# RMSNorm transposes issued between the projection matmuls of a two-layer encoder, instead of ahead of them

## The chip, the cores and the metric

The kernel runs on all 8 cores of one Trainium2 chip. Each core computes one prompt stream of 2048 frames and four sample streams of 32 frames, so every core has the same work and none waits for another. The metric is the device time of the slowest core, in microseconds (us).

## The reference

For 2176 tokens of width 1024 (17 tiles of 128 tokens), two layers are computed. What matters here is the way from the residual stream `h` to the first matmul behind each normalization:

```
rmsnorm(h, g) = h * rsqrt(mean(h*h) + eps) * g
layer A:  q, k, v = split(rmsnorm(h, g_attn[0]) @ w_a_qkv);  q, k rotated; differential attention
layer B:  k, v = split(rmsnorm(h, g_kv) @ w_kv);  q = rmsnorm(h, g_attn[1]) @ w_b_q;  band attention
each:     h = h + o @ w_o;   h = h + square(relu(rmsnorm(h, g_mlp) @ w_ff1)) @ w_ff2
```

The outputs are the final normalized `h` and the new keys and values.

## The kernel before

`h` stays in SBUF in f32 as 17 tiles. A matmul needs its input with the model width on the partitions, so each normalized tile is transposed into `A` (bf16, 8 x 128 rows, 2176 columns). `norm_to_A` does this for one gain vector: it loads the gain, broadcast to 128 partitions, into `grow`, and then per tile issues one VectorE multiply `h * rstd * grow` into one of two `xn` buffers (L338), eight 128x128 TensorE transposes into a PSUM bank (L346), and one ScalarE copy of the 128x1024 result into `A` (L349). The bank is the first half of one of the two score tiles `PS_S`, alternating. `rstd` is there for all tiles before `norm_to_A` begins.

`norm_to_A` runs five times: before the layer 0 query projection, before each of the two MLPs, before the layer 1 query projection, and behind that one for the shared keys and values.

What follows it:

- Layer 0 query: for each tile, `q_a` does 16 matmuls into a whole `PS_S` tile (L828), two VectorE multiplies out of PSUM (L839, L840), a GpSimd subtract (L841) and a VectorE add (L843) for the rotation; `q_b` of the tile before does eight transposes into one of four `pso` banks (L854) and a ScalarE copy into `B` (L858).
- MLP: the 17 tiles form five blocks (four of 512 columns, the last of 128). For each of four groups of 1024 hidden columns and each block, `up` does 64 matmuls from `A` (L757) into the `pso` banks, with a ScalarE relu (L762) and a GpSimd square (L764) for each eight; `down` does 16 matmuls a tile (L781) into `PS_S` and a VectorE add into `h` (L785). `up` of the next block is issued ahead of `down` of this one. Weights are loaded by GpSimd's DMA queue (`load_w`) at the start of the phase and then a group ahead. In layer 0 `relbias_prep` also writes a 7 MB replicated bias table to DRAM (`rep_scr`): a small load, a VectorE copy (L301) and one DMA on SP's queue.
- Layer 1 query: for each of eight output chunks and each of the five blocks, 8 matmuls (L878) and a ScalarE copy (L882).

The order on each engine is the order in which the program issues its operations: `Sched` appends every operation to its engine's list, with waits on semaphores for what it reads (`reads`), overwrites (`writes`) or shares as a PSUM bank (`excl`). No engine takes a later instruction while an earlier one waits. A phase ends with a barrier over all engines and queues, so loads of a phase are issued after all work of the one before.

Of the kernel before, what the change touches and what calls it, by code (L numbers as in the profile page):

```python
# [10 lines left out]
BF16 = mybir.dt.bfloat16  # L11
AF = mybir.ActivationFunctionType
ALU = mybir.AluOpType
# [4 lines left out]
NT = 17  # L18
# [164 lines left out]
def build_nc():  # L183
# [13 lines left out]
    g_attn_d = din("g_attn", [2, D])  # L197
# [9 lines left out]
    g_mlp_d = din("g_mlp", [2, D])  # L207
# [17 lines left out]
    with ExitStack() as es:  # L225
        S = Sched(nc, es)
# [10 lines left out]
        h = sbuf(es, "h", [128, NT, D], F32)  # L237
        A = sbuf(es, "A", [128, 8, NTOK], BF16)
        cs = sbuf(es, "cs", [128, NT, 64], F32)
        css = sbuf(es, "css", [32, 64], F32)  # L240
        ident = sbuf(es, "ident", [128, 128], BF16)
# [4 lines left out]
        rstd = sbuf(es, "rstd", [128, NT], F32)  # L246
# [6 lines left out]
        PS_S = [psum("pss0", [128, 2, 512], F32), psum("pss1", [128, 2, 512], F32)]  # L253
# [5 lines left out]
        def sbank16(i, b):  # L259
            return PS_S[i][:, b, :].bitcast(BF16)  # L260

        def obank(k):
            return PS_O[:, k, :]

        def KS(i, b):
            return ("S", i, b)

        def KO(k):
            return ("O", k)
# [7 lines left out]
        for t in range(NT):  # L277
# [5 lines left out]
             reads=["lamb"], writes=["lamt0"])  # L283
        S.op("dve", lambda e: e.tensor_tensor(lamt[:, 64:128], lamb[:, 128:192], lamb[:, 192:256], ALU.mult),
             reads=["lamb"], writes=["lamt1"])
# [3 lines left out]
             reads=["lams0", "lams1"], writes=["lams2"])  # L289
        S.op("dve", lambda e: e.tensor_tensor(neglam[:], lams[:, 3:4], lams[:, 2:3], ALU.subtract),  # L290
             reads=["lams2"], writes=["neglam"])
# [36 lines left out]
        def norm_stats():  # L328
# [2 lines left out]
                stats_tile(t)  # L331
            stats_end()

        def norm_to_A(g_ap):
            S.dma("sp", grow[:], g_ap.partition_broadcast(128), writes=["grow"])
            for t in range(NT):
                xb = xn[t % 2]
                S.op("dve", lambda e, t=t, xb=xb: e.scalar_tensor_tensor(xb[:], h[:, t, :], rstd[:, t:t + 1], grow[:],  # L338
                                                                     ALU.mult, ALU.mult),
                     reads=[("h", t), "rstd", "grow"], writes=[("xn", t % 2)])  # L340
                pt = sbank16(t % 2, 0)

                def tr(e, xb=xb, pt=pt):
                    ins = None
                    for kc in range(8):
                        ins = e.transpose(pt[:, kc * 128:(kc + 1) * 128], xb[:, kc * 128:(kc + 1) * 128], ident[:])  # L346
                    return ins
                S.op("pe", tr, reads=[("xn", t % 2), "ident"], excl=[KS(t % 2, 0)])
                S.op("act", lambda e, t=t, pt=pt: e.activation(out=A[:, :, t * 128:(t + 1) * 128],  # L349
                                                               in_=pt.rearrange("p (k c) -> p k c", k=8), func=AF.Copy),  # L350
                     writes=[("A", t)], excl=[KS(t % 2, 0)])

        def Akeys(t0, t1):
            return [("A", t) for t in range(t0, t1)]
# [375 lines left out]
            stats_end()  # L730

        def mlp(l):
            norm_to_A(g_mlp_d[l])
            if l == 0:
                relbias_prep(es_m)
            stats_begin()
            blocks = [(0, 512), (512, 512), (1024, 512), (1536, 512), (2048, 128)]
            wkeys = {}

            def load_group(fg):  # L740
                k1 = load_w(W1b[fg % 2], wff1_d[l][:, fg * 1024:(fg + 1) * 1024], ("W1", fg % 2))
                k2 = load_w(W2b[fg % 2], wff2_d[l][fg * 1024:(fg + 1) * 1024, :], ("W2", fg % 2))
                wkeys[fg] = (k1, k2)

            def up(fg, bi, seq):
                W1 = W1b[fg % 2]
                k1 = wkeys[fg][0]
                c0, n = blocks[bi]
                Hb = H1[seq % 2]
                for fc in range(8):  # L750
                    hb = fc % 4
                    ph = obank(hb)[:, 0:n]

                    def mm(e, fc=fc, ph=ph):
                        ins = None
                        for kc in range(8):
                            ins = e.matmul(ph, W1[:, kc, fc * 128:(fc + 1) * 128], A[:, kc, c0:c0 + n],  # L757
                                           start=(kc == 0), stop=(kc == 7))
                        return ins
                    S.op("pe", mm, reads=Akeys(c0 // 128, (c0 + n) // 128) + k1, excl=[KO(hb)])  # L760
                    rl = RL[fc % 2]
                    S.op("act", lambda e, ph=ph, rl=rl: e.activation(out=rl[:, 0:n], in_=ph, func=AF.Relu),  # L762
                         writes=[("RL", fc % 2)], excl=[KO(hb)])
                    S.op("pool", lambda e, fc=fc, rl=rl: e.tensor_tensor(Hb[:, fc, 0:n], rl[:, 0:n], rl[:, 0:n], ALU.mult),  # L764
                         reads=[("RL", fc % 2)], writes=[("H1", seq % 2, fc)])

            def down(fg, bi, seq):
                W2 = W2b[fg % 2]
                k2 = wkeys[fg][1]
                c0, n = blocks[bi]  # L770
                Hb = H1[seq % 2]
                for tt in range(n // 128):
                    t = c0 // 128 + tt
                    pb = t % 2
                    ps = PS_S[pb]

                    def mm2(e, tt=tt, ps=ps):
                        ins = None
                        for nh in range(2):
                            for fc in range(8):  # L780
                                ins = e.matmul(ps[:, nh, :], Hb[:, fc, tt * 128:(tt + 1) * 128],  # L781
                                               W2[:, fc, nh * 512:(nh + 1) * 512], start=(fc == 0), stop=(fc == 7))
                        return ins
                    S.op("pe", mm2, reads=[("H1", seq % 2, fc) for fc in range(8)] + k2, excl=[KS(pb, 0), KS(pb, 1)])
                    S.op("dve", lambda e, t=t, ps=ps: e.tensor_tensor(h[:, t, :], ps[:].rearrange("p a n -> p (a n)"),  # L785
                                                                  h[:, t, :], ALU.add),
                         reads=[("h", t)], writes=[("h", t)], excl=[KS(pb, 0), KS(pb, 1)])
                    if fg == 3:
                        stats_tile(t)

            work = [(fg, bi) for fg in range(4) for bi in range(len(blocks))]
            load_group(0)
            for i, (fg, bi) in enumerate(work):
                if bi == 1 and fg + 1 < 4:
                    load_group(fg + 1)
                if i == 0:
                    up(fg, bi, i)
                if i + 1 < len(work):
                    up(work[i + 1][0], work[i + 1][1], i + 1)
                down(fg, bi, i)  # L800
            stats_end()

        for layer in range(2):
            with ExitStack() as es_l:
                B = sbuf(es_l, "B%d" % layer, [128, 8, NTOK], BF16)
                with ExitStack() as es_q:
# [4 lines left out]
                    if layer == 0:  # L811
# [2 lines left out]
                        tsq = [sbuf(es_q, "tsq%d" % i, [128, D], F32) for i in range(2)]  # L814
                        qr = [sbuf(es_q, "qr%d" % i, [128, D], BF16) for i in range(2)]
                        wk = load_w(Wq, wqkv_d[:, 0:D], "Wq")
                        norm_to_A(g_attn_d[0])
                        r4 = "p (g c f) -> p g c f"

                        def q_a(t):  # L820
# [25 lines left out]
                        def q_b(t):  # L846
# [4 lines left out]
                            def tr(e):  # L851
                                ins = None
                                for kc in range(8):
# [5 lines left out]
                                                               in_=pt.rearrange("p (k c) -> p k c", k=8), func=AF.Copy),  # L859
                                 writes=[("B", kc, jt) for kc in range(8)], excl=[KO(t % 4)])  # L860
                        for t in range(NT + 1):
                            if t < NT:
                                q_a(t)
                            if t >= 1:
                                q_b(t - 1)
                    else:
                        wk = load_w(Wq, wbq_d, "Wq")
                        norm_to_A(g_attn_d[1])
                        blocks = [(0, 512), (512, 512), (1024, 512), (1536, 512), (2048, 128)]
                        n_ = 0  # L870
                        for c in range(8):
                            for bi, (c0, n) in enumerate(blocks):
                                pk = obank(n_ % 4)[:, 0:n]

                                def mm(e, c=c, c0=c0, n=n, pk=pk):
                                    ins = None
                                    for kc in range(8):
                                        ins = e.matmul(pk, Wq[:, kc, c * 128:(c + 1) * 128], A[:, kc, c0:c0 + n],  # L878
                                                       start=(kc == 0), stop=(kc == 7))
                                    return ins  # L880
                                S.op("pe", mm, reads=Akeys(c0 // 128, (c0 + n) // 128) + wk, excl=[KO(n_ % 4)])
                                S.op("act", lambda e, c=c, c0=c0, n=n, pk=pk: e.activation(out=B[:, c, c0:c0 + n], in_=pk, func=AF.Copy),  # L882
                                     writes=[("B", c, bi)], excl=[KO(n_ % 4)])
                                n_ += 1
# [162 lines left out]
```

How the kernel before makes its waits and increments, by code:

```python
        def emit(e):  # L97
            for s, v in waitl:
                e.wait_ge(s, v)
            fn(e).then_inc(sem, 1)
# [18 lines left out]
        def emit(e):  # L119
            for s, v in waitl:
                e.wait_ge(s, v)
            e.dma_start(out=out, in_=in_).then_inc(sem, 16)
# [18 lines left out]
            def emit(e, mine=mine):  # L141
                for s, v in mine:
                    e.wait_ge(s, v)
```

## Time and profile before

| | |
|---|---|
| median of 3 runs | 3362.86 us (3253.79 to 3450.89) |
| profiled execution, whole | 3243.37 us |
| its span on the slowest core | 3241.8 us (cores: 3204.5 to 3241.8) |
| mean granted TensorE clock | 0.865 to 0.873 of full speed |
| TensorE matmuls busy | 2497.9 us (77%) |
| VectorE busy | 1057.1 us (33%) |
| ScalarE busy | 1272.2 us (39%) |
| GpSimd busy | 795.3 us (25%) |

The span is from the first to the last instruction of a core. A clock of 1.0 is 2.4 GHz and 0.5 is 1.2 GHz. All times below are on the time axis of the slowest core, from the start of its span.

### The profile page before, as it was taken

How to read it: one execution, taken by the hardware profiler on the slowest of the kernel's cores; microseconds unless marked ns; L12 is line 12 of the kernel's file. 1: busy time of each engine (PE TensorE's matmuls, PEld its weight loads, DVE VectorE, ACT ScalarE, POOL GpSimd, SP SyncE). 2: the span in 40 equal slices, each digit the busy share in tenths (PEclk: the TensorE clock that was granted, in tenths of full speed). 3: DMA queues.
4: the chain of work that ended last, by engine and by line, in shares of the span. 5: the costliest groups of instructions: out<-in, count | busy, mean ns of one | idle time of the engine just before them, and what ended most of it. 6: DMA issues, size and time to landing. Idle time of an engine off the chain costs nothing. (4 is left out here: it accounts for less than half of the span.)

```text
span 3241.8 us, 51579 instructions; the slowest of 8 cores (3204.5 to 3241.8 us)
## 1 busy us (share of the span) xinstructions
PE 2497.9 (77%) x15805; PEld 1277.6 (39%) x15984; DVE 1057.1 (33%) x1908; ACT 1272.2 (39%) x2551; POOL 795.3 (25%) x1307
## 2 busy tenths in 40 slices
PE   0867767777777767999997967676677757999994
PEld 0433343343343334444443544443334424444442
DVE  0643433433433424111112243344444423111214
ACT  3335545545545534211123454454555524112131
POOL 0241231331331211432331022212122202333230
PEclk9988978977977977999998867777788778999997
DMA  5031341341341224920201023222322223220203
GB/s 152 1 55 15 47 61 14 48 61 14 48 61 14 42 40 71 131 49 5 53 1 33 7 43 38 34 29 31 38 28 34 30 33 59 52 53 5 48 1 117
DMA packets 235852, 137.73 MB, mean 42 GB/s; under 512 B 160304, under 2 KB 205632, under 8 KB 235584
## 3 DMA queue, kind: packets, MB, share of 16 engines
q0 software_dynamic: 172576, 75.61, 19.2%
q1 hardware_dynamic: 63008, 58.81, 7.2%
q8 instruction: 135, 2.21, 0.3%
q14 instruction: 133, 1.09, 0.1%
HBM read 170.65 MB, written 39.32 MB: 65 GB/s over the span
## 5 line engine op out<-in xcount | busy, mean ns | idle before, releaser
L762 ACT ACTIVATE RL<-pso 128x512 f32<-128x512 f32 (+1 forms) x320 | 170.3, 533 | 647.2 <-PE pso L757 638.7
L785 DVE TENSOR_TENSOR h<-pss,h 128x1024 f32<-128x1024 f32 x136 | 166.5, 1225 | 784.0 <-PE pss L781 784.0
L542 ACT ACTIVATE PT<-pss 128x1024 bf16<-128x1024 f32 (+1 forms) x320 | 283.2, 895 | 163.2 <-PE pss L537 155.9
L552 ACT ACTIVATE PT<-SB 128x1024 bf16<-128x1024 f32 x224 | 176.6, 803 | 163.9 <-DVE SB L549 112.8
L757 PE MATMUL pso<-A,W1b 128*128 128x512 bf16 (+1 forms) x1256 | 237.3, 346 | 3.6 <-ACT RL L762 2.3
L757 PE MATMUL pso<-A,W1a 128*128 128x512 bf16 (+1 forms) x1256 | 238.5, 348 | 1.6 <-issue 0.4
L764 POOL TENSOR_TENSOR H1a<-RL 128x512 bf16<-128x512 f32 (+1 forms) x160 | 145.3, 911 | 328.1 <-ACT RL L762 276.3
L764 POOL TENSOR_TENSOR H1b<-RL 128x512 bf16<-128x512 f32 (+1 forms) x160 | 145.4, 911 | 310.2 <-ACT RL L762 267.6
L385 PE MATMUL pss<-Wkv,A 128*128 128x256 bf16 (+1 forms) x1280 | 182.9, 299 | 29.9 <-DMA Wkv<-w_kv 14.4
L537 PE MATMUL pss<-B,KT 64*128 64x512 bf16 (+3 forms) x944 | 177.4, 378 | 29.7 <-DVE T2a L477 15.2
L470 POOL TENSOR_TENSOR T<-T 128x512 f32<-128x512 f32 (+1 forms) x40 | 46.1, 1153 | 580.6 <-DVE T L468 580.6
L757 PEld LDWEIGHTS pso<-A,W1b 128*128 128x128 bf16 x1280 | 114.9, 98 | 124.7 <-issue 2.9
L757 PEld LDWEIGHTS pso<-A,W1a 128*128 128x128 bf16 x1280 | 115.4, 98 | 123.2 <-issue 3.3
L385 PE MATMUL pso<-Wkv,A 128*128 128x256 bf16 (+1 forms) x1280 | 163.4, 277 | 0.0
L549 DVE SCALAR_TENSOR_TENSOR SB<-pss,G 128x1024 f32<-128x1024 f32 (+3 forms) x152 | 137.0, 912 | 61.0 <-PE pss L537 53.2
L561 PE MATMUL pso<-PT,V 128*128 128x512 bf16 (+3 forms) x296 | 109.2, 369 | 57.1 <-ACT T2a L465 26.0
L385 PEld LDWEIGHTS pss<-Wkv,A 128*128 128x128 bf16 (+1 forms) x1280 | 128.3, 106 | 58.7 <-issue 33.5
L723 PE MATMUL pss<-Wo,B 128*128 128x512 bf16 x532 | 120.6, 388 | 39.2 <-DMA Wo<-w_b_o 19.4
L562 PE MATMUL pso<-PT,V 128*128 128x512 bf16 (+1 forms) x320 | 121.1, 378 | 33.1 <-ACT PT L542 26.4
L537 PEld LDWEIGHTS pss<-B,KT 64*128 64x128 bf16 x944 | 46.0, 94 | 225.7 <-issue 222.1
L346 PE MATMUL pss<-ident,xn 128*128 128x128 bf16 x408 | 50.1, 301 | 107.7 <-DVE xn L338 106.3
L410 ACT ACTIVATE k<-kst 128x128 bf16<-128x128 f32 (+1 forms) x320 | 98.8, 309 | 77.1 <-POOL kst L361 39.4
(181 smaller groups left out, 4449.9 us busy)
## 6 DMA issues: line engine op xcount, KB each, us to landing
h<-x SPq DMA_DIRECT2D x17, 512.0 KB, 22.2
y<-ys SPq DMA_DIRECT2D x17, 512.0 KB, 2.7
ak<-kst SPq DMA_DIRECT2D x128, 64.0 KB, 1.6
av<-vst SPq DMA_DIRECT2D x128, 64.0 KB, 1.6
CK<-cak POOLq DMA_DIRECT2D x32, 256.0 KB, 6.8
CV<-cav POOLq DMA_DIRECT2D x32, 256.0 KB, 5.8
W1a<-w_ff POOLq DMA_DIRECT2D x16, 512.0 KB, 10.3
W2a<-w_ff POOLq DMA_DIRECT2D x16, 512.0 KB, 18.2
```

The source lines that it names most:

```text
L385: ins = e.matmul(pk, A[:, kc, c0:c0 + P], Wkv[:, kc, :], start=(kc == 0), stop=(kc == 7))
L537: ins = e.matmul(ps[:, a, c0:c1], KT[64 * a:64 * a + 64, kb * 128:(kb + 1) * 128], B[64 * a:64 * a + 64, u, j * 512 + c0:j * 512 + c1], st ...
L542: S.op("act", lambda e: e.activation(out=pt[:, :, c0:c1], in_=ps[:, :, c0:c1], func=AF.Exp, scale=0.125), writes=[("PT", n % npt)], excl=p ...
L549: S.op("dve", lambda e: e.scalar_tensor_tensor(sb_[:, :, c0:c1], ps[:, :, c0:c1], 0.125, G[:, :, u0 + c0:u0 + c1], ALU.mult, ALU.add), rea ...
L552: S.op("act", lambda e: e.activation(out=pt[:, :, c0:c1], in_=sb_[:, :, c0:c1], func=AF.Exp), reads=[("SB", n % 2)], writes=[("PT", n % npt)])
L561: e.matmul(obank(0)[:, c0:c1], V[:, kb, 0, :], pt[:, 0, c0:c1], start=first, stop=last)
L562: e.matmul(obank(1)[:, c0:c1], V[:, kb, 0, :], pt[:, 1, c0:c1], start=first, stop=last)
L723: ins = e.matmul(ps[:, nh, :], B[:, kc, t * 128:(t + 1) * 128], W[:, kc, nh * 512:(nh + 1) * 512], start=(kc == 0), stop=(kc == 7))
L757: ins = e.matmul(ph, W1[:, kc, fc * 128:(fc + 1) * 128], A[:, kc, c0:c0 + n], start=(kc == 0), stop=(kc == 7))
L762: S.op("act", lambda e, ph=ph, rl=rl: e.activation(out=rl[:, 0:n], in_=ph, func=AF.Relu), writes=[("RL", fc % 2)], excl=[KO(hb)])
L764: S.op("pool", lambda e, fc=fc, rl=rl: e.tensor_tensor(Hb[:, fc, 0:n], rl[:, 0:n], rl[:, 0:n], ALU.mult), reads=[("RL", fc % 2)], writes=[ ...
L785: S.op("dve", lambda e, t=t, ps=ps: e.tensor_tensor(h[:, t, :], ps[:].rearrange("p a n -> p (a n)"), h[:, t, :], ALU.add), reads=[("h", t) ...
```

## The change

`norm_to_A` is split into `norm_begin`, which loads the gain, and `norm_tile(t, bank)`, which does one tile. `norm_to_A` remains as the two together and is still used for the shared keys and values. At the four other places tiles are normalized between the matmuls that read them. The operations, their shapes and their number stay as they were.

```diff
+        def norm_tile(t, bank=None):
+            bank2d, bkey = bank if bank is not None else (PS_S[t % 2][:, 0, :], KS(t % 2, 0))
+            xb = xn[t % 2]
+            S.op("dve", lambda e: e.scalar_tensor_tensor(xb[:], h[:, t, :], rstd[:, t:t + 1], grow[:], ALU.mult, ALU.mult),
+                 reads=[("h", t), "rstd", "grow"], writes=[("xn", t % 2)])
...
+            S.op("pe", tr, reads=[("xn", t % 2), "ident"], excl=[bkey])
+            S.op("act", lambda e: e.activation(out=A[:, :, t * 128:(t + 1) * 128],
+                                               in_=pt.rearrange("p (k c) -> p k c", k=8), func=AF.Copy),
+                 writes=[("A", t)], excl=[bkey])
...
         def mlp(l):
-            norm_to_A(g_mlp_d[l])
+            norm_begin(g_mlp_d[l])
+            for t in range(4):
+                norm_tile(t)
             if l == 0:
                 relbias_prep(es_m)
...
                 if i + 1 < len(work):
+                    if work[i + 1][0] == 0:
+                        c0n, nn = blocks[work[i + 1][1]]
+                        for t in range(c0n // 128, (c0n + nn) // 128):
+                            norm_tile(t)
                     up(work[i + 1][0], work[i + 1][1], i + 1)
                 down(fg, bi, i)
...
-                        norm_to_A(g_attn_d[0])
+                        norm_begin(g_attn_d[0])
+                        norm_tile(0)
+                        norm_tile(1)
...
                         for t in range(NT + 1):
+                            if t + 2 < NT:
+                                norm_tile(t + 2, (obank((t + 2) % 4), KO((t + 2) % 4)))
                             if t < NT:
                                 q_a(t)
                             if t >= 1:
                                 q_b(t - 1)
...
-                        norm_to_A(g_attn_d[1])
+                        norm_begin(g_attn_d[1])
+                        for t in range(4):
+                            norm_tile(t)
...
                             for bi, (c0, n) in enumerate(blocks):
+                                if c == 0 and bi + 1 < len(blocks):
+                                    c0n, nn = blocks[bi + 1]
+                                    for t in range(c0n // 128, (c0n + nn) // 128):
+                                        norm_tile(t)
```

## Rows read from the trace of the kernel before

**Rows 1.** Windows by engine: busy us (instructions), then PEclk, DMA share, GB/s.
```profile
75.00:100.00 25.00, 17.19 (x136) 13.15 (x136) 21.27 (x18) 17.32 (x17) 0.00 (x0) 1.00 0.00 1
1262.00:1287.00 25.00, 17.09 (x136) 13.36 (x138) 21.73 (x19) 17.57 (x18) 0.00 (x0) 0.50 0.93 161
1290.50:1763.00 472.50, 466.32 (x2317) 219.92 (x2358) 83.28 (x68) 104.19 (x194) 162.50 (x184) 1.00 0.28 42
```

**Rows 2.** Timeline of layer 0's normalization: start, us, engine, line; idle before in brackets.
```profile
75.19 2.48 DVE L338 SCALAR_TENSOR_TENSOR xn<-h,rstd,grow 128x1024 bf16<-128x1024 f32 x2 [0.17 <-DVE rstd L326]
79.39 1.01 PE L346 MATMUL pss<-ident,xn 128*128 128x128 bf16 x8 [0.56 <-DVE xn L338]
81.69 1.02 ACT L349 ACTIVATE A<-pss 128x1024 bf16<-128x1024 bf16 x1 [0.17 <-PE pss L346]
101.06 9.29 PE L828 MATMUL pss<-Wq,A 128*128 128x512 bf16 x31 [2.07 <-ACT A L349]
```

**Rows 3.** Timeline of layer 0's query loop, its last two tiles.
```profile
173.47 3.62 PE L828 MATMUL pss<-Wq,A 128*128 128x512 bf16 x16
176.93 0.61 PE L854 MATMUL pso<-ident,qr 128*128 128x128 bf16 x8
177.19 1.22 DVE L839 TENSOR_TENSOR tcq<-pss,cs 128x1024 f32<-128x1024 f32 x1 [1.74 <-PE pss L828]
179.65 0.69 DVE L843 TENSOR_TENSOR qr<-tcq,tsq 128x512 bf16<-128x512 f32 x1
181.81 1.01 PE L854 MATMUL pso<-ident,qr 128*128 128x128 bf16 x8 [4.27 <-POOL qr L841]
```

**Rows 4.** Windows of 1 us after the last dense matmuls of rows 3.
```profile
180.00:181.00 1.00, 0.00 (x0) 0.00 (x0) 0.34 (x1) 0.00 (x0) 1.00 (x1) 1.00 0.00 0
181.00:182.00 1.00, 0.19 (x3) 0.22 (x4) 0.00 (x0) 0.00 (x0) 0.45 (x1) 0.53 0.00 0
```

**Rows 5.** Timeline of the key/value normalization, right behind the layer 1 query matmuls.
```profile
1856.89 1.06 PE L346 MATMUL pss<-ident,xn 128*128 128x128 bf16 x16
1861.41 1.02 ACT L349 ACTIVATE A<-pss 128x1024 bf16<-128x1024 bf16 x1 [0.53 <-PE pss L346]
```

**Rows 6.** Windows over the same stretch.
```profile
1858.00:1860.00 2.00, 0.61 (x8) 0.46 (x8) 2.00 (x2) 1.69 (x3) 0.00 (x0) 1.00 0.00 0
1862.00:1864.00 2.00, 1.56 (x14) 1.05 (x11) 1.94 (x2) 1.46 (x2) 0.00 (x0) 0.50 0.00 0
```

**Rows 7.** Timeline where the MLPs and layer 1's query begin: first normalization, first matmuls.
```profile
1262.20 5.03 DVE L338 SCALAR_TENSOR_TENSOR xnm<-h,rstd,growm 128x1024 bf16<-128x1024 f32 x4 [7.91 <-DMA growm<-g_mlp]
1287.01 29.25 PE L757 MATMUL pso<-A,W1a 128*128 128x512 bf16 x125 [0.22 <-issue]
1290.41 25.35 PEld L757 LDWEIGHTS pso<-A,W1a 128*128 128x128 bf16 x118 [0.27 <-issue]
1316.10 13.98 PE L781 MATMUL pss<-W2a,H1a 128*128 128x512 bf16 x63
1329.91 13.98 PE L757 MATMUL pso<-A,W1a 128*128 128x512 bf16 x62
2729.89 28.04 PE L757 MATMUL pso<-A,W1a 128*128 128x512 bf16 x125 [0.22 <-issue]
1772.63 5.03 DVE L338 SCALAR_TENSOR_TENSOR xn<-h,rstd,grow 128x1024 bf16<-128x1024 f32 x4 [8.77 <-DMA grow<-g_attn]
1797.59 37.40 PE L878 MATMUL pso<-A,Wq 128*128 128x512 bf16 x196 [0.22 <-issue]
```

**Rows 8.** The group of VectorE adds behind `down`: mean ns, idle before.
```profile
L785 DVE TENSOR_TENSOR h<-pss,h 128x1024 f32<-128x1024 f32 x136 | 166.5, 1225 | 784.0 <-PE pss L781 784.0
```

**Rows 9.** DMA issues from 1316 to 1370 us, and the bias table's: KB each, us to landing.
```profile
W1b<-w_ff POOLq DMA_DIRECT2D x4, 512.0 KB, 39.9
W2b<-w_ff POOLq DMA_DIRECT2D x4, 512.0 KB, 49.3
rep_scr<-ext SPq DMA_DIRECT2D x1, 7168.0 KB, 76.2
```

**Rows 10.** Landing of four weight loads each, issued 1255.7, 2701.1 and 1768.2 us.
```profile
DMA to landing us min/median/max: 9.0/13.1/16.4
DMA to landing us min/median/max: 7.6/10.2/12.9
DMA to landing us min/median/max: 7.3/9.9/12.6
```

More of the change, by code:

```diff
@@ L332, in norm_stats, with norm_begin, tr @@
             stats_end()
+        def norm_begin(g_ap):
+            S.dma("sp", grow[:], g_ap.partition_broadcast(128), writes=["grow"])
+        def norm_tile(t, bank=None):
[3 more added lines that the diff above has]
+                 reads=[("h", t), "rstd", "grow"], writes=[("xn", t % 2)])
+            pt = bank2d.bitcast(BF16)
+            def tr(e):
+                ins = None
+                for kc in range(8):
+                    ins = e.transpose(pt[:, kc * 128:(kc + 1) * 128], xb[:, kc * 128:(kc + 1) * 128], ident[:])
+                return ins
+            S.op("pe", tr, reads=[("xn", t % 2), "ident"], excl=[bkey])
+            S.op("act", lambda e: e.activation(out=A[:, :, t * 128:(t + 1) * 128],
+                                               in_=pt.rearrange("p (k c) -> p k c", k=8), func=AF.Copy),
+                 writes=[("A", t)], excl=[bkey])
         def norm_to_A(g_ap):
-            S.dma("sp", grow[:], g_ap.partition_broadcast(128), writes=["grow"])
+            norm_begin(g_ap)
             for t in range(NT):
[L337 to L351, printed above, removed]
+                norm_tile(t)
         def Akeys(t0, t1):
@@ L872, in build_nc @@
                             for bi, (c0, n) in enumerate(blocks):
+                                if c == 0 and bi + 1 < len(blocks):
+                                    c0n, nn = blocks[bi + 1]
+                                    for t in range(c0n // 128, (c0n + nn) // 128):
+                                        norm_tile(t)
                                 pk = obank(n_ % 4)[:, 0:n]
```

## The prediction

> **What bounds the kernel now.** I read three views, in this order: windows, to see where TensorE is not full; the timeline of each place that the change touches, for the order on each engine; and DMA landings, for what would be late next. In the windows the reader sees two kinds of stretch. In an MLP TensorE is full: 466 of 472.5 us, at full clock [rows 1]. In a normalization (five of them, 25 us each) VectorE is the fullest (21 of 25 us), TensorE is two thirds busy with transposes only, and no projection matmul runs [rows 1]. Four of these, some 100 us or 3% of the span, are what the change can hide. The timelines show that the query loop of layer 0 already runs as a pipeline: TensorE does tile t+1's matmuls while VectorE and GpSimd rotate tile t. Its first matmuls start at 101.06 and the last tile's at 173.47 [rows 2, 3]: 72.4 us for 16 steps, 4.5 us a tile.
>
> **The change, part by part.** Nothing is removed: 68 tiles keep one multiply, eight transposes and one copy each. What counts is the order in each engine's list.
>
> *Layer 0 query.* The loop now issues, for each t, normalization of tile t+2, matmuls of t, transposes of q(t-1). In VectorE's list the multiply of tile t+3 thus stands behind the whole rotation of tile t, which waits for the matmuls of t. In TensorE's list the transposes of t+3 stand ahead of the matmuls of t+1. So the matmuls of t+1, whose input is ready, are held up by a transpose that waits for VectorE. One period is a closed chain: 16 matmuls, 3.62; to VectorE's start 0.10 (177.19 less 177.09); the rotation 3.15 (177.19 to 180.34) [rows 3]; the multiply 1.24 (half of 2.48); to TensorE 0.15 [rows 2]; eight transposes until the next matmul 0.44 when warm (as 0.61 in the trace, overlapping its neighbour) [rows 3]. Sum 8.7 us, where 4.5 stood. What is queued behind the waiting transpose: the matmuls and q transposes of that tile, and with these ScalarE's copies; GpSimd is long done.
>
> The clock adds to this. After the last matmuls of the loop TensorE had 0.61 us of transposes and then 4.27 us of nothing, and the granted clock had gone from 1.0 to 0.53 within the window from 181 [rows 3, 4], that is from 2.4 to 1.2 GHz. The new period has the same shape: one set of q transposes, then 4.65 less 0.44, 4.2 us, of nothing. If the clock falls, the waiting transposes take 1.01 in place of 0.61 (+0.4), and the first matmuls run at half rate: 3.4 us long at 1287.01 to 1290.41, under 1 us in the other MLP by its shorter total (28.04 against 29.25 for as many matmuls) [rows 7]; half of it is lost, so 0.4 to 1.7, with 1.3 as my value. A cold period is then 10.4 us. I take 10 of the 14 as cold, as the one like case in the trace was, and allow for the phase at which the fall comes. The first matmuls can begin when tile 2's transposes (79.39 to 80.40 [rows 2]) are through: 80.5, in place of 101.06. Fourteen periods, 14 x 8.7 + 10 x 1.7 = 139, then two tiles with no normalization at 4.4 each, 8.8: the last tile's matmuls start at 228.1 and not 173.5. **+55 us.** Bounds: all warm 80.5 + 122 + 8.8 = 211.3, **+38**; matmuls cold throughout (3.4 more a tile, 12.5 a period) **+91**.
>
> The Trainium skill, TensorE: Matmul & The Clock Gate, section "HAM oscillation — how this bites in real kernels", describes a loop whose every tile starts at the low clock because each wait lets it fall. By that rule all 14 periods would be cold; the trace agrees in its one like case, and the rule is the third rival below.
>
> *MLPs.* Gain: the first `up` need not wait for 17 tiles. In layer 1 of them it can start when four tiles and W1 are there. Four tiles take 75.19 to 82.71, 7.5 us [rows 2]; the last of W1's loads is issued 2.2 us behind the first and lands 12.9 us later, at 2716.2 [rows 10], in place of 2729.89 [rows 7]: -13.7. In layer 0 the same gives 1255.7 + 2.2 + 16.4 = 1274.3 [rows 10] against 1287.01 [rows 7], -12.7 at best. But the bias table's VectorE copy now comes behind 4 tiles and not 17, so its 76 us DMA starts near 1268 and not 1286, in the middle of W1. Loads that met it in the trace took 40 to 49 us to land [rows 9]. About 0.6 of W1's 2 MB are left then; I take 5 us of delay, first `up` at 1279, **-8**, and bound it by 0 and -12.7. W2 is needed near 1314; it has some 45 us from the table's start, and rows 9 say 49: 0 to 12 us more, I take 0.
>
> Cost: before, the blocks follow one another with no gap on TensorE (1316.10 + 13.98 is 1330.08, the next starts at 1329.91) [rows 7]. Now transposes stand ahead of `up` for blocks 1 to 4. Block 1: its first two tiles are multiplied under `up`, the rest is the pattern that the key/value normalization shows behind matmuls: from 1856.9 to the fourth copy's end at 1862.4, 5.6 us [rows 5]. Blocks 2 and 3: the multiplies stand in VectorE's list behind the four adds of `down`, so they begin 0.1 + 1.23 after `down` ends [rows 8], and then four tiles take 7.5 [rows 2]: 8.8 each. Block 4, one tile: 1.3 + 1.3 + 0.15 + 1.0 + 0.1 + 1.0 = 4.9. Sum 28. In such a stretch the clock falls although transposes go on (1.0 before 1860, 0.50 from 1862) [rows 6], so 1 us more at each, four times: **32 us** an MLP, in `up` and `down` that had no gap. Net: layer 0 +24, layer 1 +18. Bounds: +15.5 and +14.5 with no clock loss; +44 and +25 with the table in the way and 2.5 us lost at each start.
>
> *Layer 1 query.* The loads allow 1768.2 + 2.2 + 12.6 = 1783.0 [rows 10]; but tiles 4 to 7 are issued ahead of block 0's matmuls, so these start at about 1785, not 1797.6 [rows 7]. VectorE sets the pace, and does two multiplies under each block's matmuls; the matmuls now run between transposes, cold (3.4 in place of 1.73 us a block), and chunk 0 ends between 6 us earlier (warm) and 2 us later. I take **-2**.
>
> GpSimd's and SP's queues get nothing new; the gain vector's load stays where it was.
>
> Sum: 55 + 24 + 18 - 2 = **+95 us**. Against the profiled execution's own 3243.4 this is **3338 us**. The median of the runs shown is 3362.9, 119 us above that execution, with the fastest run at 3253.8; the sum is made for an execution like the profiled one.
>
> **Rivals.**
> 1. *Serial, but warm.* The same waits, the clock stays up. For it: within a 4.27 us gap it held for 3.5 [rows 3, 4]. Sum of the lower bounds 38 + 15.5 + 14.5 - 6 = +62: 3305.
> 2. *Hidden, faster.* The mechanism is the transposes of tile t+3 finding `xn` ready, so that each first wait goes and nothing comes in its place. Place: VectorE's multiply ahead of the rotation. It saves 20.6 in the query, 8 and 13.7 in the MLPs, 12.6 in layer 1's: -55, 3188. It decides if the new wait per query tile is under 20.6 / 14 = 1.5 us. Against it: the multiply is behind the rotation in an in-order list, and the chain gives 4.2.
> 3. *Cold throughout.* Each period starts cold and many of its matmuls stay so: 91 + 44 + 25 + 2 = +162, 3405 (all 14 periods at 10.4 would be +62 there, 3345, near the forecast).
> 4. *The bias table in W2's way* alone: +12 on any of these, in the range.
>
> **How the numbers follow.** Forecast (with rival 4) 0.55; serial and warm 0.18; cold throughout 0.17; hidden 0.05; smaller waits than worked out, net near +20, 0.05. The range leaves out the hidden case, the near-zero one and the far end of the cold one: 3290 to 3425, where the upper end is the cold sum plus part of the difference that runs of one kernel show here. About 2% (65 us) is what a measurement of this kernel can tell from no change; the warm case lies at that border and is split in half, and of the forecast nearly all is above. Slower 0.79, within 2% 0.16, faster 0.05. The likeliest case's own range is 3315 to 3375.
>
> **What would show it.** In the query loop: matmul sets 8.7 to 10.4 us apart, TensorE idle about 4 us before each normalization transpose with VectorE's multiply named as releaser, and the clock swinging. In the MLPs: first `up` near 1279 and 2716 on the old axis, then gaps of 5 to 9 us before `up` of blocks 1 to 3 in the first group only. Wrong if the query loop keeps near 4.5 us a tile, if W1 lands later than the fourth tile by much more than 5 us in layer 0, or if the MLP gaps are under 3 us.

## The result, and the profile after

The kernel after the change takes 3399.0 us (median of 10 runs, 3371.0 to 3608.7), the one before 3295.6 us (10 runs, 3235.8 to 3477.6). In some executions of either kernel the four cores of one die take some per cent longer, which the ratio leaves out and which also befell cores 0 to 3 in the profile after (3365 to 3455 us, where cores 4 to 7 took 3345 to 3367). The ratio is **1.045, with a 95% interval of 1.041 to 1.049**: the change makes the kernel 4.5% slower, some 145 us on 3240. The forecast was slower by 95 us, or 2.9% of its base: the direction and the place were right, the size was short by 50 us.

I read core 5 after (span 3345.3 us) against core 5 before (3216.9 us). The time axes of the two differ from that of the rows ahead by some microseconds, so stages are measured from their own first transpose.

The query loop of layer 0, one tile, all engines but the weight loads (timeline: start, us, engine, line; idle before in brackets):

```profile
151.56 4.88 PE L842 MATMUL pss<-Wq,A 128*128 128x512 bf16 x16
156.27 0.61 PE L868 MATMUL pso<-ident,qr 128*128 128x128 bf16 x8
156.54 1.23 DVE L853 TENSOR_TENSOR tcq<-pss,cs 128x1024 f32<-128x1024 f32 x1 [6.04 <-PE pss L842]
159.00 0.69 DVE L857 TENSOR_TENSOR qr<-tcq,tsq 128x512 bf16<-128x512 f32 x1
159.16 1.64 POOL L855 TENSOR_TENSOR qr<-tcq,tsq 128x512 bf16<-128x512 f32 x1 [9.74 <-DVE tsq L854]
159.61 2.28 DVE L340 SCALAR_TENSOR_TENSOR xn<-h,rstd,grow 128x1024 bf16<-128x1024 f32 x1
162.15 1.01 PE L347 MATMUL pso<-ident,xn 128*128 128x128 bf16 x8 [5.26 <-DVE xn L340]
```

This is the chain that the prediction described, against [rows 3]: matmuls, rotation, multiply, transposes, and TensorE idle for 5.26 us with VectorE's multiply as the releaser. Two of its members are not as expected. The multiply (L340) takes 2.28 us, where it took 1.28 in the trace before (1.24 from start to start [rows 2]), and it overlaps GpSimd's subtract (159.16 to 160.80). And the 16 matmuls take 4.88 us, where they took 3.62 [rows 3]; in the next period of this core they take 5.99. The granted clock falls in the wait. It is the first of the last three numbers of each window (PEclk, DMA share, GB/s):

```profile
159.00:160.00 1.00, 0.00 (x0) 0.00 (x0) 1.00 (x2) 0.00 (x0) 0.83 (x1) 1.00 0.00 0
161.00:162.00 1.00, 0.00 (x0) 0.00 (x0) 0.89 (x1) 0.00 (x0) 0.00 (x0) 0.50 0.00 0
100.00:250.00 150.00, 83.98 (x400) 41.54 (x401) 65.52 (x50) 25.60 (x25) 20.89 (x13) 0.78 0.00 1
```

The first two windows are 1 us each in the wait of that tile; the third is most of the loop, at a mean clock of 0.78. Before, on the same core, the loop was at 1.0 with TensorE busy 58.5 of 65 us:

```profile
100.00:165.00 65.00, 58.49 (x331) 27.73 (x332) 41.19 (x41) 12.47 (x13) 21.33 (x13) 1.00 0.00 1
```

Here are the four stages on core 5. Each is counted from its first transpose: the layer 0 query to the last q transposes, an MLP to the first `up` of its second group, the layer 1 query to the first transposes of the key/value normalization.

| stage (us) | before | after | difference | forecast |
|---|---|---|---|---|
| layer 0 query | 105.1 | 189.0 | +83.9 | +55 |
| MLP, layer 0 | 138.1 | 163.3 | +25.2 | +24 |
| MLP, layer 1 | 137.6 | 162.7 | +25.1 | +18 |
| layer 1 query | 82.7 | 80.7 | -1.9 | -2 |

They add up to 132 us. That covers what this core lost (its span grew by 128 us) and is the low end of the interval (4.1% of 3240 is 132). The other 13 us of the 145 are not traced.

In the MLP of layer 1 the first `up` starts 9.7 us after the first transposes, not 22.9. These 13.2 us are then lost nearly three times over, in waits (28.7 us) and in matmuls at the low clock (some 10 us):

```profile
2794.72 16.28 PE L765 MATMUL pso<-A,W1a 128*128 128x512 bf16 x64 [4.22 <-DMA W1a<-w_ff]
2810.84 1.06 PE L347 MATMUL pss<-ident,xnm 128*128 128x128 bf16 x16
2816.95 15.42 PE L765 MATMUL pso<-A,W1a 128*128 128x512 bf16 x64 [1.26 <-ACT A L350]
2832.21 13.98 PE L789 MATMUL pss<-W2a,H1a 128*128 128x512 bf16 x64
2848.85 0.61 PE L347 MATMUL pss<-ident,xnm 128*128 128x128 bf16 x8 [2.67 <-DVE xnm L340]
2854.92 16.90 PE L765 MATMUL pso<-A,W1a 128*128 128x512 bf16 x64 [1.26 <-ACT A L350]
2894.43 15.93 PE L765 MATMUL pso<-A,W1a 128*128 128x512 bf16 x64 [1.26 <-ACT A L350]
2928.71 5.36 PE L765 MATMUL pso<-A,W1a 128*128 128x128 bf16 x64 [1.26 <-ACT A L350]
```

Ahead of blocks 1 to 4 `up` comes 6.1, 8.9, 9.0 and 4.7 us late (for block 2: `down` starts at 2832.21 and, as in the other blocks, the next matmul could follow 13.8 us later, at 2846.0; `up` starts at 2854.92). Every full `up` takes 15.4 to 16.9 us, where one with no gap around it takes 13.98 [rows 7].

### The profile page after: what moved, and what is told of

Same layout as the page of the kernel before. It is cut to its first block and busy times, and to the rows that moved or that the text cites. A ratio compares the mean times of both kernels' runs of the same rounds, so it can differ in the third digit from the quotient of the medians.

```text
span 3454.7 us, 51620 instructions; the slowest of 8 cores (3345.3 to 3454.7 us)
## 1 busy us (share of the span) xinstructions
PE 2618.4 (76%) x15984; PEld 1302.7 (38%) x15984; DVE 1069.8 (31%) x1908; ACT 1271.3 (37%) x2551; POOL 796.9 (23%) x1307
## 5 line engine op out<-in xcount | busy, mean ns | idle before, releaser
L765 PE MATMUL pso<-A,W1a 128*128 128x512 bf16 (+1 forms) x1280 | 270.4, 379 | 24.4 <-DMA W1a<-w_ff 14.3
L765 PE MATMUL pso<-A,W1b 128*128 128x512 bf16 (+1 forms) x1280 | 264.4, 372 | 2.0 <-ACT RL L770 2.0
L765 PEld LDWEIGHTS pso<-A,W1a 128*128 128x128 bf16 x1280 | 125.3, 107 | 166.8 <-issue 83.2
L567 PE MATMUL pso<-PT,V 128*128 128x512 bf16 (+1 forms) x320 | 119.6, 374 | 83.9 <-DVE PT L551 32.4
L574 PE MATMUL pso<-PT,V 128*128 128x512 bf16 x224 | 81.9, 366 | 89.3 <-ACT T1a L494 56.9
L789 PE MATMUL pss<-W2b,H1b 128*128 128x512 bf16 x576 | 139.7, 408 | 0.0
L789 PE MATMUL pss<-W2a,H1a 128*128 128x512 bf16 x576 | 133.8, 395 | 1.2 <-DMA W2a<-w_ff 1.2
```

The costliest lines, as they stand in the source:

```text
L567: e.matmul(obank(0)[:, c0:c1], V[:, kb, 0, :], pt[:, 0, c0:c1], start=first, stop=last)
```

## The experiments

**One part at a time.** e1 keeps `norm_to_A` in the MLPs and in layer 1's query; e2 keeps it in both queries; e3 keeps it in the layer 0 query and the MLPs.

```diff
 MLPs, in e1 and e3:
-            norm_begin(g_mlp_d[l])
-            for t in range(4):
-                norm_tile(t)
+            norm_to_A(g_mlp_d[l])
 layer 0 query, in e2 and e3:
-                        norm_begin(g_attn_d[0])
-                        norm_tile(0)
-                        norm_tile(1)
+                        norm_to_A(g_attn_d[0])
 layer 1 query, in e1 and e2:
-                        norm_begin(g_attn_d[1])
-                        for t in range(4):
-                            norm_tile(t)
+                        norm_to_A(g_attn_d[1])
```

The `norm_tile` calls inside the loops of these places go with them.

> Only the layer 0 query loop interleaves the normalization; the MLPs and layer 1's query keep norm_to_A. Theory A (most of the loss is the closed chain of VectorE rotation, multiply, transpose in this loop): period 11.9 us a tile as in the trace after, loop about +83 us, total 2.3 to 2.8% over the kernel before. Rival B (the loop costs what was predicted, +55, and the rest lies elsewhere): 1.6 to 1.8%.

> Only the MLPs interleave. Theory A: first up 13 us earlier in each, then four waits of 6.1, 9.2, 9.0, 4.6 us and 7 us of low clock: +23 to +25 us for each MLP, 1.3 to 1.6% over the kernel before. Rival B (what is saved ahead of the first up pays for the waits): within 0.3% of before.

> Only layer 1's query interleaves. Theory A: -2 to -8 us in the stage, 0 to 0.3% faster than before. Rival B (chunk 0 stays at the low clock between transposes): +2 to +6 us.

Measured: e1 1.026 times the kernel before (1.023 to 1.029), e2 1.017 (1.013 to 1.021, from two executions). For e3 the runs gave no ratio; its profile shows the stage at 80.9 us on core 5 and 80.3 on core 4, in place of 82.7 and 82.8, a gain of 1.8 and 2.5 us at the low edge of theory A. The two slower parts make 4.3% together, as the whole does within its interval. More than half is the loop of 17 tiles in layer 0. Rival B is out in all three (e1: 1.6 to 1.8%; e2: within 0.3%; e3: a loss of 2 to 6 us).

**Is it the wait or the clock?** e4 puts 16 more matmuls per tile into the wait:

```diff
                             if t >= 1:
                                 q_b(t - 1)
+                            if t >= 1 and t + 3 < NT:
+                                def dummy(e, t=t):
+                                    ins = None
+                                    for _ in range(16):
+                                        ins = e.matmul(obank(t % 4), A[:, 0, t * 128:(t + 1) * 128],
+                                                       Wq[:, 0, 0:512], start=True, stop=True)
+                                    return ins
+                                S.op("pe", dummy, reads=[("A", t)] + wk, excl=[KO(t % 4)])
```

> The whole change, and behind the q transposes of each tile 16 matmuls more (3.5 us at 2.4 GHz) into a free PSUM bank, whose result is overwritten; they stand where TensorE waits for VectorE. Theory A (half of the excess of a period over 8.7 us is the clock that falls in the wait): the clock stays at 1.0 in the loop, the period falls from 11.9 to about 9.7 us, -30 us against the kernel after the change, although TensorE gets more work. Rival B (the excess is the wait itself, the clock does not matter): period 11.9 or more, no gain.

Measured: 1.031 (1.028 to 1.035), where the whole change is 1.045. With 208 matmuls more (16 in each of 13 periods) the kernel is faster. Timeline of e4's loop, core 5:

```profile
151.77 3.62 PE L842 MATMUL pss<-Wq,A 128*128 128x512 bf16 x16
155.67 3.62 PE L886 MATMUL pso<-Wq,A 128*128 128x512 bf16 x16
158.57 2.29 DVE L340 SCALAR_TENSOR_TENSOR xn<-h,rstd,grow 128x1024 bf16<-128x1024 f32 x1
161.11 0.61 PE L347 MATMUL pso<-ident,xn 128*128 128x128 bf16 x8 [1.82 <-DVE xn L340]
```

And the window over its loop from 100 us on, at full clock throughout:

```profile
100.00:220.00 120.00, 96.36 (x584) 47.81 (x583) 65.17 (x49) 24.55 (x24) 20.54 (x13) 1.00 0.00 1
```

The period is 9.78 us (151.77 to the next tile's matmuls at 161.55), not 11.96 (the mean of the 14 after the change, 79.63 to 247.14). So the low clock costs 2.2 us a period, 30 us over the loop, and the other 9.8 us are the chain itself. The whole stage takes 160.2 us in place of 189.0, that is 28.9 less; its first two sets of matmuls, which have no filled wait ahead of them, still run partly at the low clock (4.24 and 5.72 us). The two ratios differ by 1.3%, or 43 us; the 14 us beyond the stage are not traced, and the two intervals leave room for them.

**Why 2.28 us for the multiply?** e5 moves the subtract of the rotation:

```diff
-                            S.op("pool", lambda e: e.tensor_tensor(dst4[:, :, 0, :], tc[:, :, 0, :], ts[:, :, 1, :], ALU.subtract),
+                            S.op("dve", lambda e: e.tensor_tensor(dst4[:, :, 0, :], tc[:, :, 0, :], ts[:, :, 1, :], ALU.subtract),
```

> The whole change, with the first half of the rotation's end moved from GpSimd to VectorE, so that no GpSimd operation runs beside the multiply. Theory A (the multiply takes 2.28 us in place of 1.28 because GpSimd's subtract runs beside it): the multiply is back at 1.28 us in the loop, and the period is about the same, as VectorE now does 0.7 us more itself. Rival B (the multiply is slower for its PSUM or ScalarE neighbours, or the bank): it stays at 2.28 us and the period grows by 0.7 us.

e5 has no ratio, only its trace. The group of multiplies in the layer 0 query (busy us, mean ns), on core 5, first in e5 and then in e4, which has the subtract on GpSimd:

```profile
L340 DVE SCALAR_TENSOR_TENSOR xn<-h,rstd,grow 128x1024 bf16<-128x1024 f32 x17 | 21.7, 1280 | 0.4 <-PE pss L347 0.2 <-DVE rstd L326 0.2
```

```profile
L340 DVE SCALAR_TENSOR_TENSOR xn<-h,rstd,grow 128x1024 bf16<-128x1024 f32 x17 | 35.7, 2108 | 0.4 <-PE pss L347 0.2 <-DVE rstd L326 0.2
```

Without GpSimd beside it the multiply is back at 1.28 us, with the same bank and shape and with TensorE and ScalarE doing the same work. So the 1.0 us come from GpSimd's subtract, and rival B is out. Theory A had the period stay about the same; it falls from 11.96 to 11.27 us. VectorE has 0.6 us more of rotation and 1.0 us less of multiply, so TensorE's wait is 4.87 us in place of 5.26; the rest is TensorE's own work, which runs a little less at the low clock. The Trainium skill, SBUF — State Buffer, section "Who interferes with whom", says that a VectorE instruction with two SBUF inputs contends with a GpSimd instruction that reads SBUF; `h` and `grow` are two such inputs, and e5 agrees. Here it is the one that began second that takes longer. In e7 below it is the other way round: the multiply runs beside the squares of the MLP (a GpSimd operation of 1.04 us) and begins 0.28 us ahead of one; it keeps its 1.28 us, and the square takes 1.90:

```profile
1251.34 1.28 DVE L340 SCALAR_TENSOR_TENSOR xnm<-h,rstd,growm 128x1024 bf16<-128x1024 f32 x1 [9.31 <-PE pss L347]
1251.62 1.90 POOL L772 TENSOR_TENSOR H1a<-RL 128x512 bf16<-128x512 f32 x1 [1.61 <-ACT RL L770]
1253.79 1.04 POOL L772 TENSOR_TENSOR H1a<-RL 128x512 bf16<-128x512 f32 x1 [0.27 <-ACT RL L770]
```

**Where in the lists?** e6 leaves VectorE's order as the change has it, and issues the transposes of tile t+2 behind the matmuls of tile t:

```diff
                             if t + 2 < NT:
-                                norm_tile(t + 2, (obank((t + 2) % 4), KO((t + 2) % 4)))
+                                norm_mul(t + 2)
                             if t < NT:
                                 q_a(t)
+                            if t + 2 < NT:
+                                norm_tr(t + 2, (obank((t + 2) % 4), KO((t + 2) % 4)))
```

(`norm_tile` is cut into its multiply and the rest; the MLPs and layer 1's query are as before the change.)

> Only the layer 0 query loop interleaves, with the transposes of tile t+2 issued behind the matmuls of tile t and not ahead of them; VectorE's order is that of the change. Theory A (the loss is the place of the transposes in TensorE's list): no wait of 5 us any more, VectorE's work of 5.4 us a tile sets the period, and the whole loop ends 5 to 25 us earlier than before the change (0.2 to 0.8% faster). Rival B (the loss is VectorE's order, so the chain stays): as e1, 2.5% slower.

Measured: 0.9985 (0.9973 to 0.9997), and the stage takes 95.4 us on core 5, in place of 105.1 before and 189.0 after. The stage is as theory A has it; the ratio gives some 5 us, a little under its 0.2 to 0.8%. Its loop:

```profile
149.69 3.62 PE L843 MATMUL pss<-Wq,A 128*128 128x512 bf16 x16
151.52 2.29 DVE L339 SCALAR_TENSOR_TENSOR xn<-h,rstd,grow 128x1024 bf16<-128x1024 f32 x1
154.07 0.61 PE L350 MATMUL pso<-ident,xn 128*128 128x128 bf16 x8 [0.76 <-DVE xn L339]
154.96 3.62 PE L843 MATMUL pss<-Wq,A 128*128 128x512 bf16 x16
```

The multiply now runs under matmuls. The period is 5.27 us, which is VectorE's work with the slow multiply in it, and TensorE waits 0.76 us. One line's place in TensorE's list is worth some 94 us of this stage. VectorE's order, which e6 keeps, does no harm without it, so rival B is out. Whether the other way to open the chain, VectorE's multiply ahead of the rotation (rival 2 of the prediction), would do as well was not run.

**The MLPs.** e7 normalizes the next block's tiles between the chunks of `up` (the queries as before); e10 is the same with the bias table written in the last group. In both, the change's calls of `norm_tile` ahead of the next `up` are gone.

```diff
                     S.op("pool", lambda e, fc=fc, rl=rl: e.tensor_tensor(Hb[:, fc, 0:n], rl[:, 0:n], rl[:, 0:n], ALU.mult),
                          reads=[("RL", fc % 2)], writes=[("H1", seq % 2, fc)])
+                    if fg == 0 and bi + 1 < len(blocks):
+                        tn = (c0 + n) // 128 + fc // 2
+                        if fc % 2 == 1 and tn < (blocks[bi + 1][0] + blocks[bi + 1][1]) // 128:
+                            norm_tile(tn)
```

> Only the MLPs interleave, and the tiles of the next block are normalized between the eight chunks of this block's up (behind chunks 1, 3, 5 and 7) in place of ahead of the next up. Theory A (the waits come from four tiles in a row behind down's adds): gaps ahead of up go, the first up is still 13 us earlier, 13 transposes of 0.45 us are added between matmuls: each MLP 5 to 9 us shorter than before the change, 0.3 to 0.6% faster. Rival B (the multiply beside GpSimd's squares takes 2.3 us and holds TensorE up in each chunk pair): no better than before, or slower by up to 10 us.

> Only the MLPs interleave, between the chunks of up, and the bias table's write is moved to the last group of the layer 0 MLP. In e7 down of block 0 waited 2.7 us for W2 and then ran at the low clock. Theory A: that wait goes, and the layer 0 MLP gets 4 to 5 us shorter than in e7; 0.3 to 0.5% faster than before in all. Rival B: W2 is late from its own load and the wait stays.

e7's runs gave no ratio. On core 5 its MLPs take 138.2 and 133.9 us (before: 138.1 and 137.6; after: 163.3 and 162.7). The waits ahead of `up` are gone but for one of 1.3 us ahead of block 1, and the multiply keeps its 1.3 us, so rival B is out. But theory A's 5 to 9 us an MLP were not reached: layer 1 won 3.7 us, layer 0 nothing, and for layer 0 the timeline names the reason:

```profile
1282.68 15.66 PE L793 MATMUL pss<-W2a,H1a 128*128 128x512 bf16 x64 [2.68 <-DMA W2a<-w_ff]
```

`down` waits for W2 and then runs partly at the low clock. With the table moved (e10) this wait is not there and the MLP takes 135.3 us, 2.9 less, not the 4 to 5 expected: from the first `up` to the second group it is 5.0 us shorter (123.5 in place of 128.5), but W1 came 2 us later on this core. The MLP of layer 1 takes 132.1 us. e10 is 0.997 times the kernel before (0.995 to 0.9985). The other cores bear out the part on W2: `down` waits 1.8 to 5.0 us for it on all eight cores in e7, and on none in e10.

**The table in the change itself.** e9 is the whole change with the table's write moved to the last group.

```diff
-            if l == 0:
-                relbias_prep(es_m)
...
+                if l == 0 and fg == 3 and bi == 0:
+                    relbias_prep(es_m)
```

> The whole change, with the bias table's write moved from behind the first four tiles to the last group of the layer 0 MLP. Theory A (the table hardly hurts, since W1 is late in the layer 1 MLP too, which has no table): the wait for W1 ahead of the first up stays 4 to 4.5 us in both MLPs, and only W2's wait of about 1 us in layer 0 goes. Rival B (as predicted, the table delays W1 by 5 us): the layer 0 MLP's first up comes 3 to 5 us earlier after the first transposes than with the table early.

e9, too, has only its trace. The first `up` of layer 0's MLP on core 5 waits 4.75 us for W1 and starts 10.2 us after the first transposes; with the table early it was 4.94 and 10.4. So on this core the table does not hold up W1. W2's wait, 0.78 us after the change, goes, as theory A has it, and the layer 0 MLP takes 161.7 us, 1.6 less. In layer 1 W1's wait is 3.06 us here, below the 4 to 4.5 expected, with no table near.

For W1 core 5 does not speak for all. In e7 the first `up` waits 4.2 to 11.4 us for it over the eight cores (mean 7.6), in e10, with the table late, 4.0 to 7.0 (mean 5.3). In layer 1 of e7, which has no table, it is 3.4 to 7.5. Core 1 of e7 shows the longest wait for W2 together with one of the longest for W1:

```profile
1279.57 5.31 PE L765 MATMUL pso<-A,W1a 128*128 128x512 bf16 x16 [10.86 <-DMA W1a<-w_ff]
1319.11 16.37 PE L793 MATMUL pss<-W2a,H1a 128*128 128x512 bf16 x64 [5.02 <-DMA W2a<-w_ff]
```

But e4, which also has the table early, waits only 3.3 to 6.1 us. So what the early table costs W1 lies between nothing and some microseconds, by core and by execution, and stays open; that it delays W2 is shown.

**All four, mended.** e8 joins e6's query, e10's MLPs and the changed layer 1 query.

> All four places interleave, mended: in the layer 0 query the transposes stand behind the matmuls, in the MLPs the next block's tiles are normalized between the chunks of up, layer 1's query is as changed, and the bias table is written in the last group of the layer 0 MLP. Theory A (what was lost is the order in the lists, not interleaving as such): -10 us in the layer 0 query, -5 to -7 in each MLP, -2 in layer 1's query: -20 to -26 us against the kernel before, 0.6 to 0.8% faster. Rival B (interleaving gives nothing beyond the query loop, because transposes cost TensorE what the saved start gives): within 0.3% of before.

Measured: **0.994 (0.9915 to 0.996)**, the lowest ratio of all versions. On core 5 the layer 0 query takes 94.6 us (-10.5), the MLPs 134.8 and 132.3 (-3.3, -5.3). With the 2 us of layer 1's query this is -21 us or 0.65%, which the ratio bears out. Theory A is right in sum, and rival B (within 0.3%) is out; the layer 0 MLP gains less than its 5 to 7 us.

## Why the prediction was right and where it was wrong

The mechanism was right; what failed is the size of two terms in the sum for the query loop. The chain took the multiply at 1.24 us, and it took 2.28. The clock was taken to fall in 10 of the 14 periods at 1.7 us each, and it fell in all 14 at 2.2 us each. These two turn +55 into +83.9. In the MLPs the clock's term, "1 us more at each", was too low as well: in layer 1 it measured some 2 us at each of five blocks. The four stages then make 132 us where 95 were forecast, which names 37 of the 50 us that were missing; the other 13 are open.

- *The closed chain in the query loop.* Right, and the main cause: e1 isolates it, e6 opens it with one move.
- *"The multiply (1.24)".* **Wrong.** The duration came from a stretch in which GpSimd was idle [rows 1, 2]; in its new place GpSimd's subtract runs beside it. It takes 2.28 us (e5: 1.28 without that neighbour). The chain at full clock is then 9.78 us in e4, where 8.7 was summed: 14 x 1.08 = 15 us of what was missing.
- *"I take 10 of the 14 as cold", with 1.3 us lost.* **Too low.** All 14 periods lose the clock, and each loses 2.2 us (11.96 less 9.78), not 1.7 in ten of them: 14 x 2.18 - 17 = 14 us. It is not only the longer wait, 5.26 and not 4.2 us: in e5 the wait is 4.87 us and every set of matmuls behind one still takes 4.58 to 6.11 us, where 3.62 is full speed. The one like case in the rows was cold as well, so four warm periods had no row to stand on. The part of rival 3 that says each period starts cold was right; its other part, matmuls cold throughout, was not: of 16, which would take 7.0 us cold and 3.62 warm, they took 4.88 and 5.99 by turns (why by turns is not shown). Together the two terms are 29 us, the whole miss of this stage (83.9 less 55).
- *MLPs, the waits.* In layer 1 6.1, 8.9, 9.0, 4.7 us, sum 28.7, against 5.6, 8.8, 8.8, 4.9, sum 28: right, by the same steps.
- *MLPs, the clock.* "1 us more at each, four times" was too low. In layer 1, blocks 0 to 4 of `up` lost about 2.3, 1.4, 2.9, 1.9 and 1.6 us, 10 in all, of which 0.6 were there before. Against the 4 us forecast these are 5.6 us more, and with 0.7 from the waits and 0.5 from the start they make up the 7 us missing in layer 1.
- *MLPs, the start.* -13.2 in layer 1 against -13.7. In layer 0 the table was to cost 5 us of the 12.7; on core 5 it cost none (e9), start -12.5. This error of 4.5 hid the clock's in layer 0: +25.2 against +24 is luck, two wrong terms that cancel.
- *Layer 1 query.* -1.9 against -2; its own experiment shows -1.8 and -2.5.
- *Rival 2 (hidden, faster)* had its point at 1.5 us of wait per tile. After the change it is over 5; in e6 0.76, and there the stage is indeed faster.
- *The base.* The forecast of 3338 us stands on a profiled execution of 3243 us and lies below the median shown beside it, 3362.9; read against that median it would say faster, which its own sum does not. As a change the forecast was +2.9% and the result +4.5%. On the base of 3243 us the range of 3290 to 3425 is +1.4 to +5.6%, and 4.5% falls into it by luck: its upper part was there for matmuls that stay cold throughout, and for the table holding W2 up by 12 us (after the change: 1.2 us at most), and neither came.
- *A bound that does not add up.* The +44 for layer 0's MLP does not follow from its terms: 28 and four times 2.5, with nothing gained at the start, are 38.

## What to carry to other kernels

When work is interleaved, draw for one period which instruction of each in-order list waits for which, and look for a cycle that passes through two engines: a helper that issues multiply and transposes together can only be placed where both fit, and here the right place for one was the wrong place for the other. Issue an operation behind the independent work that can cover its input, not ahead of it. And take an operation's duration from a stretch with the same neighbours: the same multiply cost 1.28 or 2.28 us depending on what GpSimd did beside it.

## What the runs showed of the hardware that was not expected

- Filling a wait with matmuls whose result nobody reads made the kernel 1.3% faster (1.045 to 1.031), because the clock stayed at 2.4 GHz; the real matmuls of each tile went from 4.88 and 5.99 us by turns to 3.62.
- The VectorE multiply with two SBUF inputs took 1.0 us longer beside a GpSimd subtract of 1.64 us that had begun 0.45 us before it. Where the multiply began first, by 0.28 us, it kept its 1.28 us and GpSimd's square took 1.90 in place of 1.04 us (e7).
- The bias table's 76 us DMA stretched the landings of the next group's W1 and W2 to 40 and 49 us when these were issued behind it [rows 9]. Issued 7 us behind W2's first load, after the change, it stretched W2's landings on core 5 to 21.8 to 49.1 us, where they were 17.2 to 22.5 with the table late (e9). W1, issued first, was not delayed on core 5 (wait 4.94 us with it, 4.75 without); on other cores this is open.
